# Five gemms of a two-block transformer step with 512 streamed columns and token rows, and a start that takes x and weights in turn

### What is the reference?

```python
h = x
hn = _rmsnorm(h, norm1_g[layer])
proj = hn @ w_in[layer]
...
merged = (gates[:, :, 0] * (y_lru @ w_br_lru).astype(jnp.float32)
          + gates[:, :, 1] * (y_attn @ w_br_attn).astype(jnp.float32)
          + gates[:, :, 2] * (y_mem @ w_br_mem).astype(jnp.float32)).astype(x.dtype)
x = x + rmsnorm(merged @ w_out, norm_mix_post)      # w_out 2048 x 2048
hm = rmsnorm(x, norm_mlp_pre)
u = jnp.square(jax.nn.relu(hm @ w_up))              # w_up 2048 x 8192
x = x + rmsnorm(u @ w_down, norm_mlp_post)          # w_down 8192 x 2048
```

### Which lines change?

The second output gemm (`out2`) and the four down gemms of the second feed-forward (`ffn2`) make the activations stationary and stream 512 weight columns at a time, so that their outputs are rows: tokens on the partitions, 2048 features along the free axis. Their weights are laid out for this on the host. The residual is transposed into rows during `out2`, four transposes at a time; the squares of `out2`'s output are summed along the row by ScalarE from PSUM; gain, root, residual and the last sum work on rows; and the sum is transposed back on TensorE as the operand of the up gemms. The output is stored as rows. The conversion of `merged` is spread over slots of the last branch. At the start chunks of `x` and weight units are loaded and split in turn; the squares of `x` are taken by ScalarE and added by VectorE, not by GpSimd, and the tables are loaded after the fourth unit.

```diff
-    out2 = Gemm(A["w_out2"], 4)
-    ffn2 = [(Gemm(A[f"w_up{c}"], 4), Gemm(A[f"w_down{c}"], 4)) for c in range(4)]
+    out2 = Gemm(A["w_out2"], 4, unroll=2)
+    ffn2 = [(Gemm(A[f"w_up{c}"], 4), Gemm(A[f"w_down{c}"], 4, unroll=2)) for c in range(4)]
...
+                        if g is in_u and b() == 0 and j < 4:
+                            sp.dma_start(H[:, 4 * j:4 * j + 4, :], A["x"][:, 4 * j:4 * j + 4, :]).then_inc(x_in[j], 16)
...
+            def rows(g, b, j, operands, squared=0):
+
+                bank = 2 * (b() % 2)
+                wait(pe, lo_done, b(SLOTS, SLOTS * g.first + j + 1))
+                if j == 0 and b() < 2:
+                    pe.wait_ge(evac[b()], g.first)
+                if j == 0 and b() >= 2:
+                    pe.wait_ge(evac[0], g.first + b() - 1)
+                    pe.wait_ge(evac[1], g.first + b() - 1)
+                    if squared:
+                        pe.wait_ge(y_sq, squared + 2 * b() - 2)
+                xh, xl, off = operands
+                for n in range(2):
+                    for k in range(2):
+                        first, end = j == 0 and k == 0, j == SLOTS - 1 and k == 1
+                        cols = slice(512 * k, 512 * k + 512)
+                        wh, wl = HI[:, j % RING, cols], LO[:, j % RING, cols]
+                        kk = off + 2 * j + k
+                        ah, al = xh[:, kk, n * P:(n + 1) * P], xl[:, kk, n * P:(n + 1) * P]
+                        o = GP[:, bank + n, :]
+                        pe.matmul(o, ah, wh, start=first, stop=False)
+                        pe.matmul(o, al, wh, start=False, stop=False)
+                        mm = pe.matmul(o, ah, wl, start=False, stop=end)
+                mm.then_inc(mm_done, 1)
...
+            def residual_turned(c):
+
+                wait(pe, h_copied, c)
+                for n in range(2):
+                    for t in range(2):
+                        mm = pe.transpose(bank_a[:, n, t * P:(t + 1) * P], H[:, 2 * c + t, n * P:(n + 1) * P], ident[:, :])
+                mm.then_inc(h_turned, 1)
...
-                    if isinstance(b(), int) and b() == 0 and j < 4:
-                        pe.wait_ge(op_lo, 8 + j + 1)
-                    units(out2, b, j, x)
-            statistics((stat_in, 5), False)
+                    if b() == 0 and j % 2 == 0:
+                        pe.wait_ge(op_lo, 8 + j // 2 + 1)
+                    if j in (1, 4):
+                        residual_turned(2 * b() + j // 4)
+                    rows(out2, b, j, x, squared=0 if b() < 2 else 2)
+
+            def sum_turned(c):
+
+                pe.wait_ge(z_done, c + 1)
+                if c >= 2:
+                    pe.wait_ge(pre_lo, c - 1)
+                for t in range(4):
+                    bank = ((bank_a, bank_s), (bank_b, bank_y))[c % 2][t // 2]
+                    for n in range(2):
+                        mm = pe.transpose(bank[:, t % 2, n * P:(n + 1) * P],
+                                          h_rows[:, n, (4 * c + t) * P:(4 * c + t + 1) * P], ident[:, :])
+                mm.then_inc(z_turned, 1)
...
-                        if first_of(b) and j < 4:
-                            pe.wait_ge(up_lo, 8 * n + 2 * j + 2)
-                        units(down, b, j, u)
-            statistics((stat_in, 7), False)
...
+            def upper_and_x(g, b, j):
+                if b() == 0 and j < 4:
+                    act.wait_ge(x_in[j], 16)
+                    for k in range(4 * j, 4 * j + 4):
+                        ins = act.activation(XH[:, k, :], H[:, k, :], ACT.Copy, scale=vec("norm1", k, 1))
+                    ins.then_inc(xh_done, 1)
+                upper(g, b, j)
+                if b() == 0 and j < 4:
+                    t = slice(4 * j, 4 * j + 4)
+                    act.activation(x_squares[:, t, :], H[:, t, :], ACT.Square).then_inc(x_sq, 1)
+                if b() == 0 and j == 3:
+                    tables_started()
...
+            def merged_chunk(c):
+                act.wait_ge(merged_done, 8 + 2 * c + 2)
+                upper_chunk(merged, XH, c)
+
+            def with_merged(late):
+                def f(slot, b):
+                    late[0](slot, b)
+                    if slot == 5:
+                        act.wait_ge(mm_done, SLOTS * (branches[2].first + 7) + 4)
+                        merged_chunk(0)
+                    if slot == 6:
+                        merged_chunk(1)
+                        merged_chunk(2)
+                return f, late[1]
...
+            def squares_of(g, source, before):
                 def f(slot, b):
-                    if slot in (3, 7):
-                        p = slot // 4
-                        wait(act, evac[p], b(1, g.first + 1))
-                        for n in range(2):
-                            k = b(4, 2 * p + n)
-                            ins = act.activation(gained[:, ix(k), :], qm[:, ix(k), :], ACT.Copy, scale=vec(name, k, 1))
-                        ins.then_inc(y_gained, 1)
+                    if g is out2 and slot in (1, 4):
+                        c = 2 * b() + slot // 4
+                        if c == 0:
+                            act.wait_ge(op_lo, 4)
+                        act.wait_ge(h_turned, c + 1)
+                        act.activation(h_rows[:, :, GC * c:GC * c + GC], bank_a[:, :, :], ACT.Copy).then_inc(h_copied, 1)
+                    if slot == 7:
+                        for n in (1, 0):
+                            src = source(b, n)
+                            wait(act, y_sq, before + 2 * b() + 1 - n)
+                            act.activation(acc[:, :, :].rearrange("p a t -> p (a t)"), src, ACT.Square,
+                                           accum_out=row_sums[:, n, b():b() + 1]).then_inc(y_sq, 1)
                 return f
...
+            def in_bank(b, n):
+                if n == 1:
+                    act.wait_ge(mm_done, SLOTS * (out2.first + b() + 1))
+                else:
+                    act.wait_ge(evac[0], out2.first + b() + 1)
+                return GP[:, 2 * (b() % 2) + n, :]
+
+            def in_rows(b, n):
+                act.wait_ge(evac[n], ffn2[3][1].first + b() + 1)
+                return y_rows[:, n, 512 * b():512 * b() + 512]
+
+            late = stream(act, out2, upper, with_merged(late), squares_of(out2, in_bank, 0), tail=lambda: merged_chunk(3))
+
+            def row_root(n):
+                act.wait_ge(y_summed, n + 1)
+                act.activation(row_cols[:, 2:4], row_cols[:, 0:2], ACT.Sqrt, scale=1.0 / D, bias=consts[:, 0:1]).then_inc(y_root, 1)
...
-                root(5, bank_y[:, 0, :], rms[:, 1, :])
-                for k in range(KT):
-                    if k % 4 == 0:
-                        act.wait_ge(post_added, k // 4 + 1)
-                    ins = act.activation(XH[:, k, :], H[:, k, :], ACT.Copy, scale=vec("mlp_pre", k, 1))
-                    if k % 4 == 3:
-                        ins.then_inc(pre_hi, 1)
-                        act.activation(qm[:, k - 3:k + 1, :], H[:, k - 3:k + 1, :], ACT.Square).then_inc(h_sq, 1)
+                row_root(0)
+                for c in range(4):
+                    act.wait_ge(z_turned, c + 1)
+                    for t in range(4):
+                        bank = ((bank_a, bank_s), (bank_b, bank_y))[c % 2][t // 2]
+                        ins = act.activation(XH[:, 4 * c + t, :], bank[:, t % 2, :], ACT.Copy, scale=vec("mlp_pre", 4 * c + t, 1))
+                    ins.then_inc(pre_hi, 1)
...
+            def x_summed():
+                first = x_squares[:, 0:4, :]
+                for n in range(1, 4):
+                    dve.wait_ge(x_sq, n + 1)
+                    tt(first, first, x_squares[:, 4 * n:4 * n + 4, :], ALU.add)
+                tt(first[:, 0:2, :], first[:, 0:2, :], first[:, 2:4, :], ALU.add)
+                dve.tensor_tensor(acc[:, 0, :], first[:, 0, :], first[:, 1, :], ALU.add).then_inc(stat_in, 1)
...
+            def body_taken(g, b):
+                wait(dve, mm_done, SLOTS * (g.first + b() + 1))
+                return GP[:, 2 * (b() % 2):2 * (b() % 2) + 2, :], slice(512 * b(), 512 * b() + 512)
+
             def out2_events(slot, b):
-                if slot in (3, 7):
-                    o, p = taken(out2, b, slot), slot // 4
-                    dve.tensor_copy(qm[:, ix(b(4, 2 * p), 2), :], o).then_inc(evac[p], 1)
+                if slot == 7:
+                    o, cols = body_taken(out2, b)
+                    if b() == 0:
+                        dve.wait_ge(rows_in, 32)
+                    for n in range(2):
+                        if n == 1:
+                            dve.wait_ge(y_sq, 2 * b() + 1)
+                        dve.tensor_tensor(yg_rows[:, n, cols], o[:, n, :], post_rows[0][:, cols], ALU.mult).then_inc(evac[n], 1)
...
+                dve.wait_ge(y_sq, 8 * n + 8)
+                dve.tensor_reduce(row_cols[:, 0:2], row_sums[:, :, :], AX.X, ALU.add).then_inc(y_summed, 1)
+                dve.wait_ge(y_root, n + 1)
```

(156 more changed lines are left out.)

94 lines of the change are left out of this document (46 added, 48 removed).

### What does the profiler show before the change?

One profiled execution on the slowest core, in us unless ns is written; L12 is line 12 of the kernel. 1 busy time (PEld: TensorE's weight loads), 2 busy tenths in 40 slices (PEclk: granted clock), 3 DMA queues, 4 the chain that ended last, 5 costly groups with the idle time before them and its releaser, 6 DMA issues.

```text
span 3382.4 us, 67296 instructions
## 1 busy us (share of the span) xinstructions
PE 3278.5 (97%) x26280; PEld 3211.7 (95%) x26280; DVE 2122.9 (63%) x2390; ACT 1546.8 (46%) x1921; POOL 503.1 (15%) x490
## 2 busy tenths in 40 slices
PE   5999999999999999999999999999998999999997
PEld 5898889999999999899999999999998999999997
DVE  7788887755555555867775666545555655555554
ACT  3444445554344344337753555444344433333343
POOL 5343343300000000603430000000002000000002
PEclk9999999999999999999999999999998999999998
DMA  6444445655555555555555444555554555555553
GB/s 216 149 154 147 157 141 146 188 184 174 186 182 178 181 180 176 161 189 171 184 181 181 162 150 143 184 178 173 177 172 149 168 182 181 184 181 186 180 180 131
DMA packets 169037, 580.50 MB, mean 172 GB/s; under 512 B 19072, under 2 KB 20864, under 8 KB 168896
## 3 DMA queue, kind: packets, MB, share of 16 engines
q1 hardware_dynamic: 160272, 558.16, 50.8%
q0 software_dynamic: 3408, 10.75, 1.0%
q10 hardware_dynamic: 5216, 9.64, 0.8%
HBM read 571.13 MB, written 7.34 MB: 171 GB/s over the span
## 4 chain that ended last, share of the span: by engine, by line
PE 87%; DVE 8%; issue 2%; ACT 2%; ACTq 0%; DMA 0%; DVEq 0%; POOL 0%; POOLq 0%; SPq 0%
PE gemm_psum L329 27%; PE gemm_psum L330 26%; PE gemm_psum L331 26%; DVE weights_lo L1121 3%; PE gemm_psum L323 1%; PE gemm_psum L324 1%; PE gemm_psum L325 1%; PE bank_b L341 1%; ACT weights_hi L691 1%; DVE projections L1396 0%; DVE x_lo L1148 0%; PE bank_s L573 0%; PE bank_b L594 0%; PE bank_s L605 0%; DVE late L1165 0%
## 5 line engine op out<-in xcount | busy, mean ns | idle before, releaser
L1121 DVE TENSOR_TENSOR weights_lo<-weights,weights_hi 128x1024 fp32r<-128x1024 f32 (+2 forms) x1104 | 1348.2, 1235 | 970.6 <-ACT weights_hi L691 964.6
L691 ACT ACTIVATE weights_hi<-weights 128x1024 fp32r<-128x1024 f32 (+2 forms) x1104 | 1109.5, 1018 | 1371.9 <-PE gemm_psum L331 1209.7
L329 PE MATMUL gemm_psum<-x_hi,weights_hi 128*128 128x256 f32 x5120 | 1466.6, 286 | 54.1 <-DVE weights_lo L1121 41.4
L330 PE MATMUL gemm_psum<-x_lo,weights_hi 128*128 128x256 f32 x5120 | 1455.3, 284 | 0.0
L331 PE MATMUL gemm_psum<-x_hi,weights_lo 128*128 128x256 f32 x5120 | 1454.9, 284 | 0.0
L329 PEld LDWEIGHTS gemm_psum<-x_hi,weights_hi 128*128 128x128 f32 x5120 | 989.4, 193 | 66.2 <-issue 36.8
L330 PEld LDWEIGHTS gemm_psum<-x_lo,weights_hi 128*128 128x128 f32 x5120 | 989.6, 193 | 0.8
L331 PEld LDWEIGHTS gemm_psum<-x_hi,weights_lo 128*128 128x128 f32 x5120 | 989.3, 193 | 0.0
L329 PE MATMUL gemm_psum<-u_hi,weights_hi 128*128 128x256 f32 x2880 | 825.7, 287 | 17.5 <-DVE weights_lo L1121 15.2
L330 PE MATMUL gemm_psum<-u_lo,weights_hi 128*128 128x256 f32 x2880 | 815.9, 283 | 0.0
L331 PE MATMUL gemm_psum<-u_hi,weights_lo 128*128 128x256 f32 x2880 | 815.8, 283 | 0.0
(11 more groups left out here) (340 smaller groups left out, 2518.3 us busy)
## 6 DMA issues: line engine op xcount, KB each, us to landing
weights<-in_w_branch SPq DMA_DIRECT2D x192, 512.0 KB, 3.2
weights<-in_w_gu SPq DMA_DIRECT2D x176, 512.0 KB, 3.4
weights<-in_w_up SPq DMA_DIRECT2D x128, 512.0 KB, 4.1
weights<-in_w_down SPq DMA_DIRECT2D x128, 512.0 KB, 4.2
weights<-in_w_dn SPq DMA_DIRECT2D x64, 512.0 KB, 3.3
weights<-in_w_in_qk SPq DMA_DIRECT2D x32, 512.0 KB, 3.2
weights<-in_w_mem_k SPq DMA_DIRECT2D x32, 512.0 KB, 3.4
weights<-in_w_mem_v SPq DMA_DIRECT2D x32, 512.0 KB, 3.4
```

Source lines behind the costliest of these rows:

```text
L329: pe.matmul(o, wh, xh[:, kk, :], start=first, stop=False)
L330: pe.matmul(o, wh, xl[:, kk, :], start=False, stop=False)
L691: act.activation(HI[:, j % RING, 0:g.kt * GC], RAW[:, j % RING, 0:g.kt * GC], ACT.Copy)\
L1121: dve.tensor_tensor(LO[:, j % RING, cols], RAW[:, j % RING, cols], HI[:, j % RING, cols].bitcast(f32), ALU.subtract).then_inc(lo_done, 1)
```

### How long did it take before?

| | |
|---|---|
| the profiled execution | 3384.05 us |
| its span | 3382.4 us |
| TensorE matmul busy | 3278.5 us (97%), 26,280 instructions |
| VectorE / ScalarE / GpSimd busy | 2122.9 / 1546.8 / 503.1 us |
| DMA | 580.50 MB, mean 172 GB/s |
| split of a unit, 128x1024: VectorE L1121, ScalarE L691 | 1235 and 1018 ns, mean |
| matmul share of the chain that ended last | 87% PE, 8% DVE |

### What was expected?

TensorE was taken to bound the kernel nearly everywhere; gains of 25 (matmuls), 5 (start), 3 (pause), 3 (norm) and 7 (tail) minus 4 (residual transposes) gave 39 us, so 3345 us, range 3328 to 3364.

### Did it help?

Run time went down by 1.2%.

The kernel after took 3342.44 us, median of 4 runs (3339.14 to 3343.18), against 3383.5 for the kernel before in the same comparison: ratio 0.9878, 95% interval 0.9867 to 0.989. The forecast was 3345.

The account below looks back on a forecast made before the run.

Parts of the forecast that it names:

- The main cause: In the five gemms: 31 cycles (13 ns) above one per column are a fixed cost per matmul; 1,920 fewer return 25 us.
- The splits: Weight splits during the gemms: 1.02 and 1.24 us a unit, well below the 2.7 us TensorE would then take.
- The tail: After the last matmul, 20.4 us: four passes instead of eight, no 1.75 us reciprocal or GpSimd sum; 7 us gained.
- the second output gemm's pause of 5.6 us: Before the second output gemm TensorE misses 47 of 169 matmuls; spreading the conversion of merged should return 3 us.
- The transposes of the residual: Inside the second output gemm: 32 transposes of the residual on TensorE, costing about 4 us.
- The start: At the kernel's start, without GpSimd's squares of x and with the weights earlier: 5 us gained.
- The norm: After the second output gemm: sums by row replace GpSimd's, while 32 new transposes join the path; 3 us gained.
- The prediction's case for the other side: A 512-column matmul costs twice a 256-column one, 0.24 us; row norm and start each lose 10 us: about 3392 us.
- the stream: In the five gemms: 384 matmuls of 512 columns replace 768 of 256 in each, returning 25 us.
- the other steps: Gains of 5 us at the start, 3 at the pause, 3 at the norm, 7 in the tail; 4 lost to residual transposes.

### Why was the prediction right?

The main cause, as forecast, is that at the full clock a matmul with its weight load costs a fixed time beside its columns. Matmuls of 256 columns start 0.120 us apart and those of 512 columns 0.2267 us, 288 and 544 cycles at the granted 2.4 GHz: 32 cycles, 13.3 ns, above one per column in both. The change spares 1,920 matmuls, 25.6 us, and with each 512-column matmul issued as two of 256 in the new row layout the kernel took 3367.53 us instead of 3342.44, 25.1 more. The prediction said 25. That time follows the columns alone is refuted by this, and so is a gain from the row layout as such, which left the pace at 0.120 us. One limit the prediction did not see: at the half clock of 1.2 GHz the starts lie 0.2136 and 0.426 us apart, 256 and 511 cycles, and nothing is left above the columns; it does not touch the sum, as the five gemms run at the full clock nearly throughout. The Trainium skill's page "TensorE: Matmul & The Clock Gate", section "Back-to-back issue gap", lists 262 and 518 cycles for 256 and 512 columns of a lone matmul at the full clock; the traces show 288 and 544 for these pairs of fp32r weight load and matmul, and the measurement decides. An estimate from that page of the Trainium skill, 6 cycles for each of 1,920 matmuls, would have been 4.8 us.

The splits were rightly judged not to bind: with 512 columns TensorE needs 2.72 us for a unit (twelve of 0.2267), VectorE splits it in 1.23 and ScalarE in 1.02, and three pairs of a down and an up gemm each gain the 5.1 us of their spared matmuls, and none of it with 256-column matmuls in rows (552.97 us for the three, 552.96 before).

The tail was put at 7 us and gained 7.9: 12.5 us from the start of the last matmul to the end instead of 20.4. Of the second output gemm's pause of 5.6 us the prediction expected 3 back, which was too little, as it went away entirely: with the merged operand converted at once again the kernel took 3347.05 us, 4.6 more, and the wait of 3.9 us returned. The transposes of the residual were put at 4 us; around one group of four the stream is 0.44 us late (two starts 0.58 and 0.32 us apart instead of 0.227), 3.5 us for eight groups.

Where single steps failed:

- The start was put at 5 us, from GpSimd's squares of x gone and the weights earlier. Up to the output gemm that held: its first weight load came 6.9 us earlier than before in one execution and 4.6 in another. What failed is that this lead would reach the end: with the old start put back the kernel took 3345.33 us, and 3344.86 when run again beside the kernel after, only 2.9 and 2.75 more. With x loaded ahead but its squares off GpSimd it took 3342.4 us, no more than with x in turn. So the 2.9 us are GpSimd's part (VectorE's 16 low pieces of x fell from 16.98 to 6.43 us), and taking x and weights in turn, worth 2.1 to 4.4 us at the output gemm, brought nothing that could be measured at the end.
- The norm was put at 3 us and its stretch shortened by 3.3, of which 0.6 is the output gemm's last four units. That this came out near is luck, the sum of two things whose sizes the prediction did not see. With the old start the stretch is 109.24 us, 6.5 shorter than before: TensorE's waits in it fall from 16.4 to 10.2 us, against which the 32 new transposes stand, and its time at half clock from 23.9 to 3.4 us. With the new start 3.2 us go back, nearly all to two stretches at half clock in running work; both traces of the kernel after and both with the old start show this.
- A new wait was not counted: TensorE stands 3.3 us in the output gemm for ScalarE's squares of the body (512 columns of its output) just ended, one body earlier than the reuse of the bank needs by the code. This was read from the trace and not tested by a run of its own.
- The prediction's case for the other side (a 512-column matmul at twice the price, norm and start each 10 us worse) was added up wrongly: by its own terms it gives 14 us more than before, 3398 us and not 3392. The measured 0.2267 us for 512 columns rules it out.

So the total, 39 us forecast and 41.1 measured, rests on the stream and the tail being right, and in its smaller part on errors of about 3 us that cancel. With the stream undone the kernel stayed 16.6 us below the kernel before (3367.53 against 3384.14 beside it), where the other steps were put at 14.

### What carries over to other kernels?

When TensorE never pauses, read the distance of the starts of two matmuls in cycles of the granted clock and subtract the columns: what is left is paid for each matmul with its weight load, and a longer stream saves it. Read it at the full clock; at 1.2 GHz nothing was left here. Lay out an end of a chain by rows when a norm over features follows; a root and a reciprocal of one value per token cost 0.29 and 0.17 us here instead of 0.47 and 1.75. And follow a gain made early through the dates of later stages: an earlier start is only worth what is left of it behind the next pause.

### What did the runs show of the hardware?

VectorE's operations take longer beside GpSimd's: 16 operations with two inputs in SBUF, the on-chip memory, took 16.98 us beside GpSimd's squares and 6.43 without them, 1.06 against 0.40 each. The Trainium skill's page "SBUF — State Buffer", section "Who interferes with whom", says that a VectorE instruction with two SBUF inputs contends with a GpSimd instruction that reads SBUF; the traces agree, with 1.06 us beside GpSimd's squares and 0.40 without them.

What a matmul costs beyond one column a cycle depends on the clock: 13.3 ns for 256 and for 512 columns at 2.4 GHz, nothing at 1.2 GHz (0.2136 and 0.426 us from start to start).

The granted clock can fall to half behind a short pause or not: in the kernel after, TensorE waits 2.05 us for VectorE's split some 26 us after it began the first up gemm, and 3.4 us at 0.50 follow, in both executions. With the old start TensorE has the same waits there (two, 3.7 to 3.8 us, the longest 2.0) and keeps the full clock, in both executions too. What decides it was not found.
